# Reciprocal roots of the expert slots: from a table made by one-hot products instead of from behind the gathered row

## Chip, cores and metric

The kernel runs on one core of a Trainium2 chip. The metric is the device time of one execution in microseconds (us). The kernel before takes 2439.97 us, the median of three runs (2438.16 to 2441.03).

## What is computed

One decoder layer in float32 for S = 1024 tokens of D = 2048 channels: RMSNorm, an input projection, three token mixers, an output projection with a residual add (result `x1`), then a second RMSNorm, a two-level router and a mixture of 32 gated MLP experts, and a last RMSNorm. What matters here is the second half, from the reference (cut):

```
h2 = rms_norm(x1, norm_ffn)           # x1 * rsqrt(mean(x1^2) + EPS) * gain
lg = h2 @ router_g_w + b              # 4 groups, top 1
le = h2 @ router_e_w + b              # 8 experts in the group, top 2
y  = (silu(h2[t] @ w1[e]) * (h2[t] @ w3[e])) @ w2[e]     # for each of a token's 2 experts
out = rms_norm(x1 + sum of the two weighted y, norm_final)
```

Here w1 and w3 are 2048 x 512 and w2 is 512 x 2048 for each expert.

## The kernel before

**Two stages.** The mixers and projections run over two halves of 512 tokens. After them the router puts each token into slots of its two experts, and the experts run one after another, 32 items of up to 128 slots. Every product is made of three float32r products (`three`, L1683): the high part of one side by the high part of the other, and the two cross terms, so that each operand exists as a rounded part (`_hi`, made by ScalarE, ACT) and a rest (`_lo`, made by VectorE, DVE).

**What a row carries.** `second_norm` multiplies x1 by the gain only and POOL stores the result to the DRAM tensor `h2_d` (named `h_d` in the profile). The reciprocal root of a token (its RMSNorm factor) is applied later. `root_of_half(h)` computes it for the four tiles of a half and writes it 16 times over into `row_rstd` (L1222); POOL stores these 16 words behind the 2048 words of each row (L685), so rows are ROW = 2064 words, 8256 bytes, long. `logits_of_half` also reads `row_rstd`.

**From the router to slots.** DVE finds the experts (L1463 to L1515). `hot` is a one-hot of the expert for each of 8 tiles and 2 choices; the rank of a token within its expert comes from two products on TensorE (PE, L1897, L1898) and two DVE operations (L1507, L1508). `at_slot` (L1510, stored in the tile `act_hi`) is a one-hot of the rank over the 128 slots. Sixteen products of `at_slot` with `hot_asg` (L1904) give the table of which token sits in which slot of which expert. From it DVE makes the indices `tok_i` and lets POOL start (semaphore `slots`).

**An expert's item.** `gather(i)` on POOL fetches the rows of item i by an indirect DMA into `xg`, in three pieces of 64, 32 and 32 slots; a piece with nothing in it is replaced by a tiny store to `spare_d`. `x_columns(i, q)` on PE transposes a quarter q of the row (4 transposes, L1680) into PSUM bank 2 or 3, `round_x(i, q)` on ACT makes `xT_hi`, `rest_of_x(i, q)` on DVE makes `xT_lo` (L1551). `rest_of_x(i, 0)` first copies word 2048 of the gathered row into `slot_rstd` (L1550), after a wait for `m_hid`, because `hidden` still reads the old value. ACT uses `slot_rstd` as the scale of the silu (`silu_of`, L1048) and DVE uses it in `hidden` (`hid`, L1561). Chunks of the weights (1 MB each, 12 for an item) are loaded by SP's queue into 12 buffers, and `chunks` on ACT and on DVE makes their `w_hi` and `w_lo`.

**Order in the loop.** The order is written by hand. `expert(i)` runs 30 times in a loop and once after it. PE: `up` of chunks 0 to 3 (first matrix of item i + 1), 4 to 7 (second), with `x_columns(i + 2, 0)` and `(i + 2, 1)` behind chunks 6 and 7, then four `down` chunks of item i, with `x_columns(i + 2, 2)` and `(i + 2, 3)` behind the first and second. Before quarter q (2 or 3) PE waits until `xT_lo` of quarter q - 2 is made, as both use one PSUM bank:

```
if q >= 2:
    pe.wait_ge(m_xlo, 4 * i + q - 1)
```

DVE's order in the same item:

```
chunks(place, 3, 10)
hidden(i + 1, turn)
rest_of_x(i + 2, 0)     # copy of the root, then xT_lo
rest_of_x(i + 2, 1)
chunks(place, 10, 11)
rest_of_x(i + 2, 2)
chunks(place, 11, 12)
rest_of_x(i + 2, 3)
chunks(place, 12, 14)
```

POOL waits for `m_xtr` (all four quarters transposed) and for `m_xlo` of the first quarter before it gathers into `xg` again, since the copy at L1550 reads `xg`.

Of the kernel before, what the change touches and what calls it, by code (L numbers as in the profile page):

```python
# [27 lines left out]
P = 128  # L28
# [45 lines left out]
ROW = D + 16  # L74

# [4 lines left out]
def build(nc, x, norm_mix, w_in, pool_w, pool_scale, sgu_ln_g, sgu_ln_b, sgu_w, sgu_b, conv_dw_w,  # L80
# [6 lines left out]
    h2_d = nc.dram_tensor("h2_d", (S, ROW), F32, kind="Internal").ap()  # L87
# [6 lines left out]
    with ctx:  # L94
# [88 lines left out]
        row_rstd = sb("row_rstd", [P, TT, ROW - D])  # L183
# [66 lines left out]

        hot_asg = hot_asg_t[:, :, :, :]
# [7 lines left out]
        xg = sb("xg", [P, ROW])  # L259
# [7 lines left out]
        sb("behind_cum", [P, 48])  # L267
# [80 lines left out]
        r_zero, r_tok = sem("r_zero"), sem("r_tok")  # L348
        r_shift, r_exp, r_hot, r_rank, r_slot, r_table, r_dest = (
# [3 lines left out]
        rstd_stored, listed = sem("rstd_stored"), sem("listed")  # L353
# [12 lines left out]
        e_list, e_tok = sem("e_list"), sem("e_tok")  # L366
# [220 lines left out]
        def _(pool):  # L587
# [38 lines left out]
            for h in range(HALVES):  # L626
# [34 lines left out]
                for n in range(D // BANK):  # L661
# [79 lines left out]
            for i in range(2):  # L741
                if i:
# [9 lines left out]
                              allow_small_or_imprecise_dtypes=True).then_inc(m_zero, 1)  # L752
                    pool.dma_start(gfin[:, :], norm_final.rearrange("(o n) -> o n", o=1).to_broadcast([P, D]))\
# [3 lines left out]
                    pool.wait_ge(m_xlo, 1)  # L757
# [6 lines left out]
            pool.wait_ge(m_xlo, 5)  # L764
# [48 lines left out]
            pool.wait_ge(listed, 2 * NT * 16)  # L813
            for i in range(E - 3, E):
# [7 lines left out]
            with pool.Fori(0, EXTRA) as i:  # L822
                with pool.If(i < n):
# [308 lines left out]
        def _(dve):  # L1132
# [81 lines left out]
            def root_of_half(h):  # L1214
# [5 lines left out]
                if h:  # L1220
                    dve.wait_ge(rstd_stored, 16 * h)
                nc.vector.reciprocal(row_rstd[:, :, :], std[:, 4:8].unsqueeze(2).to_broadcast([P, TT, ROW - D]))\  # L1222
                    .then_inc(r_rstd, 1)

            def logits_of_half(h):
                dve.wait_ge(r_tok, h + 1)
                dve.wait_ge(r_rstd, h + 1)
                do(tt(lg_all[:, h * TT:(h + 1) * TT, :],
                      ps[:, 3, 0:TT * (G + E)].rearrange("p (t n) -> p t n", t=TT),
                      row_rstd[:, :, 0:1].to_broadcast([P, TT, G + E]), ALU.mult))  # L1230
# [278 lines left out]

            tt(at_slot, iota_p[:, :].unsqueeze(1).unsqueeze(1).to_broadcast([P, NT, 2, P]),  # L1510
# [65 lines left out]

            for q in range(4):
                rest_of_x(0, q, first=True)
# [19 lines left out]
            for q in range(4):  # L1598
                rest_of_x(1, q)
            chunks(first_place(), 9, 10)  # L1600

            def expert(i, more):
# [70 lines left out]
        def _(pe):  # L1673
# [234 lines left out]


            def x_columns(i, q):  # L1910
# [6 lines left out]
                by_group = xg[:, 0:D].rearrange("s (p k) -> s k p", k=KD)  # L1917
# [123 lines left out]
```

## Time and profile before

| | |
|---|---|
| median of three runs | 2439.97 us (2438.16 to 2441.03) |
| the profiled execution | 2438.34 us, of which the span from first to last instruction is 2436.7 us |
| mean granted clock of TensorE | 0.978 of full speed |
| busy share of the span | PE 94%, DVE 74%, ACT 55%, POOL 11% |
| from the router's last inputs to the first expert product | 1135 to 1175 us |
| the 32 experts | 1175 to about 2365 us |

Starts are in us from the span's start, durations in us unless marked ns. A busy share says how long an engine worked, not whether anything waited for it; which wait ends last in a stage is read from the waits and from the instructions in order of time. "idle before <-releaser" is how long the engine had stood still before an instruction, and what let it go on.

### The profile page before, as it was taken

The page shows a single profiled execution, that of the slowest core. Times are in us where ns is not written, and L with a number is a line of the kernel's source. Part 1 is how long each engine was busy: PE and PEld are TensorE (multiplying, and loading weights), DVE is VectorE, ACT ScalarE, POOL GpSimd, SP SyncE. Part 2 cuts the span into 40 slices and gives each one's busy share as a digit, 9 for nine tenths or more (in the row PEclk, how much of TensorE's full clock was granted, in tenths as well). Part 3 has the DMA queues.
Part 4 walks back from the last instruction along what each step waited for, and adds up shares of the span by engine and source line. Part 5 has one row for each costly group of instructions (what it writes and reads, how often), then busy time and mean ns, then how long its engine had stood idle before and what let it go on. Part 6 is the DMA issues. An engine that isn't in the chain of part 4 may idle for free.

```text
span 2436.7 us, 31136 instructions
## 1 busy us (share of the span) xinstructions
PE 2285.0 (94%) x10274; PEld 1842.1 (76%) x10274; DVE 1802.7 (74%) x2104; ACT 1338.3 (55%) x1641; POOL 261.2 (11%) x356
## 2 busy tenths in 40 slices
PE   5999999999999999996799999999999999999963
PEld 4888878887888878884577777777777777777751
DVE  4688865345688865324788888888888888888857
ACT  4212253433212253231578878878878878878853
POOL 1000000000000000000112222212211101101110
PEclk9999999999999999997899999999999999999986
DMA  8333325453433323445799999999999999999969
GB/s 255 90 87 103 104 65 188 162 177 112 113 89 101 104 82 114 153 157 212 250 364 351 357 361 386 360 410 366 398 393 369 358 363 370 346 379 370 360 234 382
DMA packets 213321, 608.97 MB, mean 250 GB/s; under 512 B 15272, under 2 KB 130796, under 8 KB 155662
## 3 DMA queue, kind: packets, MB, share of 16 engines
q1 hardware_dynamic: 193390, 538.46, 61.0%
q0 software_dynamic: 19872, 69.75, 9.3%
q8 instruction: 33, 0.54, 0.1%
q14 instruction: 26, 0.21, 0.0%
HBM read 569.44 MB, written 45.56 MB: 252 GB/s over the span
## 4 chain that ended last, share of the span: by engine, by line
PE 87%; DVE 5%; ACT 3%; DMA 2%; issue 2%; SPq 0%; DVEq 0%; POOL 0%; POOLq 0%; ACTq 0%
PE ps L1685 27%; PE ps L1687 27%; PE ps L1686 27%; PE ps L1680 3%; ACT w_hi L1067 1%; DMA raw<-in_w_in 1%; DVE xT_lo L1551 1%; DVE hid L1561 1%; DMA ye_b<-yd 1%; PE ps L1720 1%; DVE raw_more L1645 0%; PE ps L1856 0%; ACT zc L983 0%; DVE act_lo L1247 0%; PE ps L2015 0%
## 5 line engine op out<-in xcount | busy, mean ns | idle before, releaser
L1685 PE MATMUL ps<-w_hi,xT_hi 128*128 128x512 f32 x1024 | 410.0, 400 | 7.3 <-DVE w_lo L1574 5.7
L1687 PE MATMUL ps<-w_hi,xT_lo 128*128 128x512 f32 x1024 | 404.4, 395 | 0.0
L1686 PE MATMUL ps<-w_lo,xT_hi 128*128 128x512 f32 x1024 | 404.3, 395 | 0.0
L1574 DVE TENSOR_TENSOR w_lo<-raw_high,w_hi 128x1024 fp32r<-128x1024 f32 x256 | 307.9, 1223 | 74.0 <-ACT w_hi L1067 72.8
L1144 DVE TENSOR_TENSOR w_lo<-raw,w_hi 128x1024 fp32r<-128x1024 f32 x176 | 208.9, 1220 | 201.5 <-ACT w_hi L852 201.2
L1685 PE MATMUL ps<-act_hi,w_hi 128*128 128x512 f32 x896 | 351.7, 393 | 0.0
L1687 PE MATMUL ps<-act_hi,w_lo 128*128 128x512 f32 x896 | 348.7, 389 | 0.0
L1686 PE MATMUL ps<-act_lo,w_hi 128*128 128x512 f32 x896 | 348.6, 389 | 0.0
L852 ACT ACTIVATE w_hi<-raw 128x1024 fp32r<-128x1024 f32 x176 | 180.6, 1057 | 297.5 <-PE ps L1687 285.3
L1574 DVE TENSOR_TENSOR w_lo<-raw_more,w_hi 128x1024 fp32r<-128x1024 f32 x256 | 310.0, 1222 | 41.3 <-ACT w_hi L1067 37.4
L1574 DVE TENSOR_TENSOR w_lo<-raw,w_hi 128x1024 fp32r<-128x1024 f32 x256 | 307.7, 1222 | 27.2 <-ACT w_hi L1067 22.0
L1067 ACT ACTIVATE w_hi<-raw_more 128x1024 fp32r<-128x1024 f32 x256 | 271.3, 1061 | 100.6 <-PE ps L1687 100.6
L1067 ACT ACTIVATE w_hi<-raw 128x1024 fp32r<-128x1024 f32 x256 | 271.1, 1060 | 69.7 <-PE ps L1687 69.7
L1067 ACT ACTIVATE w_hi<-raw_high 128x1024 fp32r<-128x1024 f32 x256 | 266.2, 1072 | 51.9 <-PE ps L1687 51.9
L1271 DVE SCALAR_TENSOR_TENSOR zc<-zv,chan,zc 128x512 f32<-128x512 f32 x360 | 241.9, 747 | 0.0
L1685 PEld LDWEIGHTS ps<-w_hi,xT_hi 128*128 128x128 f32 x1024 | 192.2, 188 | 52.6 <-issue 7.9
L1687 PEld LDWEIGHTS ps<-w_hi,xT_lo 128*128 128x128 f32 x1024 | 192.0, 187 | 47.5
L1686 PEld LDWEIGHTS ps<-w_lo,xT_hi 128*128 128x128 f32 x1024 | 192.3, 188 | 44.5
L1685 PE MATMUL ps<-w_hi,hT_hi 128*128 128x512 f32 x512 | 211.0, 412 | 3.9 <-DVE hT_lo L1565 3.9
L1687 PE MATMUL ps<-w_hi,hT_lo 128*128 128x512 f32 x512 | 202.8, 396 | 0.0
L1686 PE MATMUL ps<-w_lo,hT_hi 128*128 128x512 f32 x512 | 202.8, 396 | 0.0
L1685 PE MATMUL ps<-w_hi,act_hi 128*128 128x512 f32 x512 | 200.8, 392 | 0.0
(302 smaller groups left out, 3128.3 us busy)
## 6 DMA issues: line engine op xcount, KB each, us to landing
raw<-in_exp_w SPq DMA_DIRECT2D x128, 1024.0 KB, 10.1
raw_more<-in_exp_w SPq DMA_DIRECT2D x128, 1024.0 KB, 9.6
raw_high<-in_exp_w SPq DMA_DIRECT2D x128, 1024.0 KB, 10.2
raw<-in_w_in SPq DMA_DIRECT2D x56, 1024.0 KB, 5.5
raw<-in_w_out SPq DMA_DIRECT2D x32, 1024.0 KB, 5.2
mid<-in_x POOLq DMA_DIRECT2D x8, 1024.0 KB, 5.6
x_d<-mid POOLq DMA_DIRECT2D x8, 1024.0 KB, 5.3
h_d<-mid POOLq DMA_DIRECT2D x8, 1024.0 KB, 5.1
```

The source lines that it names most:

```text
L852: act_fn(w_hi[:, (2 * c + j) % SPLIT, :], raw[:, c % RAW, j * UNIT:(j + 1) * UNIT], ACT.Copy).then_inc(hi_ready, 1)
L1067: act_fn(w_hi[:, (2 * c + j) % SPLIT, :], place.slot(c)[:, j * UNIT:(j + 1) * UNIT], ACT.Copy).then_inc(hi_ready, 1)
L1144: tt(w_lo[:, s, :], raw[:, c % RAW, j * UNIT:(j + 1) * UNIT], w_hi[:, s, :].bitcast(F32), ALU.subtract).then_inc(lo_ready, 1)
L1271: stt(zc[:, j, :], source, w, zc[:, j, :], ALU.mult, ALU.add).then_inc(tap, 1)
L1551: tt(xT_lo[:, 4 * q:4 * q + 4, :], ps[:, 2 + q % 2, :].rearrange("p (k n) -> p k n", k=4), xT_hi[:, 4 * q:4 * q + 4, :].bitcast(F32), ALU. ...
L1561: stt(hid[:, :], ps[:, 1, :], slot_rstd[:, 0:1], silu[:, :], ALU.mult, ALU.mult).then_inc(m_hid, 1)
L1574: tt(w_lo[:, s, :], place.slot(c)[:, j * UNIT:(j + 1) * UNIT], w_hi[:, s, :].bitcast(F32), ALU.subtract).then_inc(lo_ready, 1)
L1680: last = nc.tensor.transpose(ps[:, bank, a * P:(a + 1) * P], source(a), ident[:, :])
L1685: mm(out_, s_hi, m_hi, start=start, stop=False)
L1686: mm(out_, s_hi, m_lo, start=False, stop=False)
L1687: return mm(out_, s_lo, m_hi, start=False, stop=stop)
L1720: last = mm(ps[logit_rows[a % 2], LGB[n], :].rearrange("p (t s) -> p t s", t=TT), rw[:, 4 * n + a, :], x_cols[:, a, :, :], start=a < 2, st ...
```

## The change

The root no longer travels with the row. DVE multiplies `hot` by the token's root (`hot_rstd`, in the tile `zc`), PE multiplies `at_slot` with it in sixteen more products, and the result, a table of slots by experts, is copied to `rstd_tab`. `roots_of(i)` copies column i of it to `slot_rstd`; in the loop it stands behind the last quarter of `xT_lo`. Rows of `h2_d` are 2048 words. The roots are also stored by themselves (four small stores for each half in place of one), for the item loop that only runs when an expert has more than 128 slots.

```diff
-        row_rstd = sb("row_rstd", [P, TT, ROW - D])
+        row_rstd = sb("row_rstd", [P, NT])
...
-                pool.dma_start(h2_d[rows, D:ROW].rearrange("(t p) n -> p t n", p=P), row_rstd[:, :, :])\
-                    .then_inc(rstd_stored, 16)
-
+                for t in range(h * TT, h * TT + TT):
+                    pool.dma_start(rstd_d[t * P:(t + 1) * P, :], row_rstd[:, t:t + 1]).then_inc(rstd_stored, 16)
             for n in (2, 3):
                 pool.wait_ge(h2_stored[n % 2], block_stored(HALVES - 1, n))
-            pool.wait_ge(rstd_stored, 16 * HALVES)
...
+                    pool.wait_ge(r_tab, 1)
                     pool.dma_start(gfin[:, :], norm_final.rearrange("(o n) -> o n", o=1).to_broadcast([P, D]))\
...
                 pool.wait_ge(m_xtr, 4 * i + 8)
-                pool.wait_ge(m_xlo, 4 * i + 5)
...
+                    pool.indirect_dma_start(slot_rstd[:, :], None, rstd_d,
+                                            bass.IndirectOffsetOnAxis(ap=ix_new.bitcast(U32)[:, :], axis=0),
+                                            bounds_check=S - 1, oob_is_err=False).then_inc(e_rooted, 16)
...
-                if h:
-                    dve.wait_ge(rstd_stored, 16 * h)
-                nc.vector.reciprocal(row_rstd[:, :, :], std[:, 4:8].unsqueeze(2).to_broadcast([P, TT, ROW - D]))\
-                    .then_inc(r_rstd, 1)
+                nc.vector.reciprocal(row_rstd[:, h * TT:(h + 1) * TT], std[:, 4:8]).then_inc(r_rstd, 1)
...
+            tt(hot_rstd, hot, row_rstd[:, :].unsqueeze(2).unsqueeze(3).to_broadcast([P, NT, 2, E]), ALU.mult)\
+                .then_inc(r_roots, 1)
             tt(at_slot, iota_p[:, :].unsqueeze(1).unsqueeze(1).to_broadcast([P, NT, 2, P]),
...
-            def rest_of_x(i, q, first=False):
+            def roots_of(i, column):
+
+                if type(i) is not int or i:
+                    dve.wait_ge(m_hid, i)
+                nc.vector.tensor_copy(slot_rstd[:, :], rstd_tab[:, column]).then_inc(m_rstd, 1)
+
+            def rest_of_x(i, q):
                 dve.wait_ge(m_xhi, 4 * i + q + 1)
-                if q == 0:
-                    if not first:
-                        dve.wait_ge(m_hid, i)
-
-                    nc.vector.tensor_copy(slot_rstd[:, :], xg[:, D:D + 1]).then_inc(m_rstd, 1)
...
+            dve.wait_ge(r_tab, 1)
+            do.then(nc.vector.tensor_copy(rstd_tab[:, :], ps[:, 5, 0:E]))
+            roots_of(0, slice(0, 1))
...
                     rest_of_x(i + 2, 3)
+                    roots_of(i + 2, bass.ds(i + 2, 1))
...
+            pe.wait_ge(r_roots, 1)
+            for t in range(NT):
+                for k in range(2):
+                    last = mm(ps[:, 5, 0:E], at_slot[:, t, k, :].bitcast(F32), hot_rstd[:, t, k, :],
+                              start=t == 0 and k == 0, stop=t == NT - 1 and k == 1)
+            last.then_inc(r_tab, 1)
```

The orders that follow are of the issued instructions. First DVE in the experts' loop, around `hidden(i + 1)`; `slot_rstd` is the root of an item's slots, `hid` the hidden row, `raw_more` a weight buffer. Before:

```order
L1574 TENSOR_TENSOR w_lo<-raw_more,w_hi 128x1024 [waits hi_ready]
L1555 REGISTER_ALU
L1561 SCALAR_TENSOR_TENSOR hid<-ps,slot_rstd,silu 128x512 [waits m_htr,m_rstd,unit_done,m_silu]
L1545 ISA
L1550 COPY slot_rstd<-xg 128x1 [waits m_hid,m_xhi]
L1551 TENSOR_TENSOR xT_lo<-ps,xT_hi 128x512
L1545 REGISTER_ALU
L1551 TENSOR_TENSOR xT_lo<-ps,xT_hi 128x512 [waits m_xhi]
```

With the change (its own line numbers), the same place and then the end of the item's quarters:

```order
L1565 SCALAR_TENSOR_TENSOR hid<-ps,slot_rstd,silu 128x512 [waits m_htr,m_rstd,unit_done,m_silu]
L1554 ISA
L1555 TENSOR_TENSOR xT_lo<-ps,xT_hi 128x512 [waits m_xhi]
...
L1555 TENSOR_TENSOR xT_lo<-ps,xT_hi 128x512 [waits m_xhi]
L1551 REGISTER_ALU [waits m_hid]
L1551 COPY slot_rstd<-rstd_tab 128x1
L1577 REGISTER_ALU
L1578 TENSOR_TENSOR w_lo<-raw_high,w_hi 128x1024 [waits hi_ready]
```

The copy with its wait for `hid` left the place between `hid` and the first `xT_lo` and stands behind the fourth `xT_lo`. Next DVE between the router and the first gather, where `zc` holds first the ranks and then the roots of `hot`, and `act_hi` holds `at_slot`. With the change:

```order
L1508 TENSOR_TENSOR zc<-zv,ps 128x512 [waits r_rank]
L1509 TENSOR_REDUCE zv<-zc 128x16 [waits step]
L1511 TENSOR_TENSOR zc<-zv,row_rstd 128x512 [waits step]
L1513 TENSOR_TENSOR act_hi<-iota_p,zv 128x2048
L1515 COPY carry<-ps 128x32
```

L1511 is new; before, `act_hi` followed the reduction. Last PE at the same place, with the change:

```order
L1907 MATMUL ps<-zv,tri 128x256
L1913 MATMUL ps<-hot_asg_t,act_hi 128x32 [waits r_slot]
L1913 MATMUL ps<-hot_asg_t,act_hi 128x32 x15
L1921 MATMUL ps<-zc,act_hi 128x32 [waits r_roots]
L1921 MATMUL ps<-zc,act_hi 128x32 x15
L1689 MATMUL ps<-ident,xg 128x128 [waits m_rows]
```

The sixteen products of L1921 are new; before, the transposes of the first gathered rows followed the table's products.

## Rows read from the trace of the kernel before

**Rows 1.** The page's first line: the span and the count of instructions.

```profile
span 2436.7 us, 31136 instructions
```

**Rows 2.** Busy time by stage: us, each engine's busy (count), PEclk, DMA share, GB/s.

```profile
1600.00:1800.00 200.00, 196.45 (x894) 158.46 (x895) 175.79 (x169) 162.44 (x188) 38.02 (x47) 1.00 1.01 386
```

**Rows 3.** Waits of PE and SP from 1180 to 2320: us in total, times, longest.

```profile
PE ps L1680 <- DVE xT_lo L1551: 21.9, 31, 1.5
...
SPq L471 <- DVE w_lo L1574: 933.6, 370, 7.0
```

**Rows 4.** PE in order of time, one item: start, us, line, tiles [idle <-releaser].

```profile
1525.47 0.40 PE L1687 MATMUL ps<-w_hi,hT_lo 128*128 128x512 f32 x1
1526.55 0.72 PE L1680 MATMUL ps<-ident,xg 128*128 128x128 f32 x4 [0.68 <-DVE xT_lo L1551]
```

**Rows 5.** DVE and ACT in order of time, the same item.

```profile
1524.89 0.75 DVE L1561 SCALAR_TENSOR_TENSOR hid<-ps,slot_rstd,silu 128x512 f32<-128x512 f32 x1
1525.74 0.15 DVE L1550 COPY slot_rstd<-xg 128x1 f32<-128x1 f32 x1
1525.81 1.28 DVE L1551 TENSOR_TENSOR xT_lo<-ps,xT_hi 128x512 fp32r<-128x512 f32 x2
...
1523.62 1.07 ACT L1039 ACTIVATE xT_hi<-ps 128x512 fp32r<-128x512 f32 x2
```

**Rows 6.** DVE in order of time, the item after the loop, which has no copy.

```profile
2334.03 0.74 DVE L1561 SCALAR_TENSOR_TENSOR hid<-ps,slot_rstd,silu 128x512 f32<-128x512 f32 x1
2334.69 5.02 DVE L1574 TENSOR_TENSOR w_lo<-raw_more,w_hi 128x1024 fp32r<-128x1024 f32 x4
```

**Rows 7.** DVE and PE in order of time, where the item's last quarter is done.

```profile
1533.05 1.23 DVE L1574 TENSOR_TENSOR w_lo<-raw_high,w_hi 128x1024 fp32r<-128x1024 f32 x1
...
1535.96 0.39 PE L1685 MATMUL ps<-w_hi,xT_hi 128*128 128x512 f32 x1
```

**Rows 8.** DVE and PE in order of time, from the ranks to the table of slots.

```profile
1149.16 0.69 DVE L1508 TENSOR_REDUCE zv<-zc 128x16 f32<-128x512 f32 x1
1149.88 2.29 DVE L1510 TENSOR_TENSOR act_hi<-iota_p,zv 128x2048 fp32r<-128x2048 f32 x1
...
1152.22 3.59 PE L1904 MATMUL ps<-hot_asg_t,act_hi 128*128 128x32 f32 x16 [3.83 <-DVE act_hi L1510]
...
1160.00 0.17 DVE L1540 TENSOR_TENSOR wts<-zv 128x16 f32<-128x16 f32 x1
```

**Rows 9.** PE's groups by line from 1130 to 1175: busy us, mean ns, idle before.

```profile
L1897 PE MATMUL ps<-zv,ones 128*128 128x288 f32 x2 | 1.3, 765 | 12.5 <-DVEq L1502 12.5
L1728 PE MATMUL ps<-twice,by_expert 128*128 128x36 f32 x8 | 1.1, 282 | 1.5 <-DVE by_expert L1198 1.5
```

**Rows 10.** POOL, PE and DVE in order of time, around the first gather.

```profile
1160.03 1.09 POOL L716 DMA_DIRECT2D spare_d<-ident  x2
1164.78 1.97 PE L1680 MATMUL ps<-ident,xg 128*128 128x128 f32 x8 [8.96 <-POOLq L725]
...
1166.56 0.15 DVE L1550 COPY slot_rstd<-xg 128x1 f32<-128x1 f32 x1 [6.39 <-ACT xT_hi L1039]
1166.75 1.36 DVE L1551 TENSOR_TENSOR xT_lo<-ps,xT_hi 128x512 fp32r<-128x512 f32 x2
```

**Rows 11.** DMA queues: 1160 to 1164, 2347 to 2356, 2364 to 2372: packets, MB, share.

```profile
q0 software_dynamic: 144, 0.50, 54.3%
...
q0 software_dynamic: 160, 0.57, 15.4%
...
q0 software_dynamic: 144, 0.43, 26.0%
```

**Rows 12.** POOL in order of time, the end of the second half.

```profile
1140.78 1.82 POOL L692 MEMSET xg<- 128x2064 f32 x1 [3.79 <-DMA h_d<-row_rstd]
```

**Rows 13.** Busy time by stage, where the experts begin (columns as in rows 2).

```profile
1175.00:1178.40 3.40, 3.23 (x8) 2.58 (x9) 3.40 (x4) 0.23 (x1) 0.00 (x0) 0.50 0.35 70
1178.40:1181.00 2.60, 2.60 (x13) 2.10 (x12) 1.44 (x3) 1.89 (x2) 0.00 (x0) 1.00 1.02 422
```

More of the change, by code:

```diff
@@ L86, in build @@
     x1_d = nc.dram_tensor("x1_d", (S, D), F32, kind="Internal").ap()
-    h2_d = nc.dram_tensor("h2_d", (S, ROW), F32, kind="Internal").ap()
+    h2_d = nc.dram_tensor("h2_d", (S, D), F32, kind="Internal").ap()
+    rstd_d = nc.dram_tensor("rstd_d", (S, 1), F32, kind="Internal").ap()
     yd = nc.dram_tensor("yd", (2 * S, D), F32, kind="Internal").ap()
@@ L249, in build @@
         hot_rank = zc[:, 0, :].rearrange("p (t k e) -> p t k e", t=NT, k=2)
+        hot_rstd = zc[:, 1, :].rearrange("p (t k e) -> p t k e", t=NT, k=2)
         hot_asg = hot_asg_t[:, :, :, :]
@@ L258, in build @@
         part[0] = p2
-        xg = sb("xg", [P, ROW])
+        xg = sb("xg", [P, D])
         xT_hi = sb("xT_hi", [P, KD, P], F32R)
@@ L266, in build @@
         cum = sb("cum", [P, 7, E])
-        sb("behind_cum", [P, 48])
+        rstd_tab = sb("rstd_tab", [P, E])
+        sb("behind_tab", [P, 32])
         raw_more = sb("raw_more", [P, RAW, CHUNK])
@@ L348, in build @@
         r_zero, r_tok = sem("r_zero"), sem("r_tok")
+        r_roots, r_tab = sem("r_roots"), sem("r_tab")
         r_shift, r_exp, r_hot, r_rank, r_slot, r_table, r_dest = (
@@ L352, in build @@
         h2_stored = [sem("h2_stored0"), sem("h2_stored1")]
-        rstd_stored, listed = sem("rstd_stored"), sem("listed")
+        listed, rstd_stored = sem("listed"), sem("rstd_stored")
         list_blank = sem("list_blank")
@@ L365, in build @@
         e_gathered, e_ystored = sem("e_gathered"), sem("e_ystored")
-        e_list, e_tok = sem("e_list"), sem("e_tok")
+        e_list, e_tok, e_rooted = sem("e_list"), sem("e_tok"), sem("e_rooted")
         f_x = [sem(f"f_x{t}") for t in range(NT)]
@@ L756, in _ @@
                     pool.wait_ge(m_xtr, 4)
-                    pool.wait_ge(m_xlo, 1)
                 pool.tensor_copy(ix_tok[:, :], tok_i[:, :, i]).then_inc(m_ix, 1)
@@ L763, in _ @@
             pool.wait_ge(m_xtr, 8)
-            pool.wait_ge(m_xlo, 5)
             pool.tensor_copy(ix_tok[:, :], tok_i[:, :, 2]).then_inc(m_ix, 1)
@@ L813, in _ @@
             pool.wait_ge(listed, 2 * NT * 16)
+            pool.wait_ge(rstd_stored, 16 * NT)
             for i in range(E - 3, E):
@@ L1229, in logits_of_half @@
                       ps[:, 3, 0:TT * (G + E)].rearrange("p (t n) -> p t n", t=TT),
[L1230 removed]
+                      row_rstd[:, h * TT:(h + 1) * TT].unsqueeze(2).to_broadcast([P, TT, G + E]), ALU.mult))
             def next_norm(h, q):
@@ L1575, in chunks @@
                            ALU.subtract).then_inc(lo_ready, 1)
+            dve.wait_ge(r_tab, 1)
+            do.then(nc.vector.tensor_copy(rstd_tab[:, :], ps[:, 5, 0:E]))
+            roots_of(0, slice(0, 1))
             for q in range(4):
-                rest_of_x(0, q, first=True)
+                rest_of_x(0, q)
             dve.wait_ge(m_zero, 5)
@@ L1599, in _ @@
                 rest_of_x(1, q)
+            roots_of(1, slice(1, 2))
             chunks(first_place(), 9, 10)
@@ L1915, in x_columns @@
                     pe.wait_ge(m_xlo, 4 * i + q - 1)
-                by_group = xg[:, 0:D].rearrange("s (p k) -> s k p", k=KD)
+                by_group = xg[:, :].rearrange("s (p k) -> s k p", k=KD)
                 transposes(lambda a: by_group[:, 4 * q + a, :], 2 + q % 2, 4, m_xtr)
```

3 lines of the change are left out of this document (2 added, 1 removed).

## Prediction

> **What bounds the kernel now.** The span is 2436.7 us of the 2438.34 us that the profiled execution took [rows 1]. I read the stages first. In a stretch of the experts' loop TensorE (PE) is busy for 196.45 of 200 us at full clock, while the DMA engines show a share of 1.01 [rows 2]. Both look full, so the busy shares can't say which of them sets the pace; the waits can [rows 3]. SP, which issues the weight loads, stood for 933.6 us waiting until a weight buffer came free: loads wait for the engines and not the other way round. PE has in effect one kind of wait in the loop: 31 times, 21.9 us in all, for `xT_lo` of VectorE (DVE), where it wants PSUM bank 2 back for the third quarter of transposes. So the loop is bound by PE's products plus this one stall in each item, and whatever shortens the chain that ends it shortens each item.
>
> The chain is seen in one item. PE's last product ahead of the stall starts at 1525.47, the transposes at 1526.55, after 0.68 us of idleness [rows 4]. On DVE `hid` starts at 1524.89, the copy of the root at 1525.74, `xT_lo` at 1525.81; ACT's `xT_hi`, the other input, had started at 1523.62 and needed 1.07 us for two, so it is not what was late [rows 5]. The transposes start 0.74 us after `xT_lo` does. The reader is to see that 0.85 us pass from the start of `hid` to the start of the copy though `hid` takes 0.75: the copy waits for `hid` itself. It is a small instruction at the one place of the item where DVE is on the path.
>
> The other place that matters is the way from the router to the first expert, where nothing is overlapped: ranks, `at_slot`, table, index, gather, transposes stand one behind the other [rows 8, 10].
>
> **Part 1: the copy leaves the path, 30 times.** Now `xT_lo` starts 1525.81 - 1524.89 = 0.92 us after `hid`. What it will be without copy and wait is shown by the item after the loop: there the instruction behind `hid` waits for nothing unfinished and starts 2334.69 - 2334.03 = 0.66 us after it [rows 6]. That is 0.26 us earlier. PE has 0.68 us of idleness to give, so all 0.26 reaches it, and 0.42 stays. The loop runs 30 items: 30 x 0.26 = 7.8 us. Bounds: from below only the copy's own share, 1525.81 - 1525.74 = 0.07 us or 2.1 us in all; from above the whole idleness of 0.68 us, which the rest of the chain forbids. I take 0.26, the row of the same instruction with a free successor.
>
> What is late next is the same wait, shorter. The copy's new place is covered: behind it DVE makes `w_lo` at 1533.05, done at 1534.28, and PE first needs that at 1535.96 [rows 7]. The copy costs 0.07 to 0.15 there (`hid` was done 7 us earlier), against 1.68 us of slack. If that cover were gone, the 30 copies would cost 2.1 to 4.6 us.
>
> The Trainium skill ("VectorE: DVE Perf Modes", section "The DRAIN you can't avoid") has it otherwise: the next operation can't issue until the pipe is empty, with or without a semaphore, so only the number of operations counts. By that page the wait costs nothing and part 1 shrinks to its lower bound, 2.1 us; this is a rival below.
>
> **Part 2: one more DVE operation ahead of `at_slot`.** `hot_rstd` has the shape of the ranks' operations, 128x512, of which one takes 0.69 us [rows 8]. `at_slot` waits only for the operation ahead of it, so the new one goes in at 0.61 us (0.69 less the 0.09 by which an unheld successor starts early in rows 6); with a gap like the present one it would be 0.72. All of it is on the path: PE idles 3.83 us for `act_hi` and everything after it moves. Cost 0.6 us.
>
> **Part 3: sixteen products for the roots.** They run behind the table's sixteen, which end at 1152.22 + 3.59 = 1155.81, now 1156.4. The nearest float32 row is L1728: four products of 36 columns in eight pieces, 1.1 us, 0.28 each [rows 9]; sixteen are 4.4 us, done at 1160.8. PE has nothing else to do before the gathered rows come, at about 1164.5. DVE's copies of the table follow its weights of the experts (`wts`, 1160.00, now 1160.6) and must be done before the first `xT_lo`, some 5 us later. Cost nothing; the cover is the gather. PE's new wait for `r_roots` is met earlier than the one for `r_slot` in front of it, and POOL's for the table stands ahead of a load that is wanted only at the end.
>
> **Part 4: rows of 8192 bytes.** In the loop the gather has an item's time to land and hides; POOL's dropped wait for `m_xlo` hides too, since PE's fourth quarter already waited for a later count. The first gather is on the path: POOL's small stores end at 1161.12 and the transposes start at 1164.78 [rows 10]. There queue 0 moved 0.50 MB for 54.3% of 16 engines over 4 us, 34.8 us or 69.5 us a MB; scattered rows of 8192 bytes took 15.4% of 16 x 9 us for 0.57 MB, 38.9 us a MB, in one stretch, and 26.0% of 16 x 8 us for 0.43 MB, 77 us a MB, in another [rows 11]. For 0.50 MB over 16 engines that makes 2.17 us now and between 1.2 and 2.4 after. I take 0.9 us saved, from the first stretch, as the second stands among other small loads; its bounds are -0.25 and 0.95.
>
> The Trainium skill ("DMA: Bandwidth & Descriptors", section "How a descriptor splits into AXI transactions") counts 256-byte transactions: a row of 8256 bytes takes 33 or 34 of them and one of 8192 takes 32. By that the gather's packets shrink by 3 to 6%, an estimate of under 0.15 us, and the sum would be 0.8 us smaller; no run so far shows the two sizes side by side.
>
> **Part 5: small ends.** The copy also leaves the first item: `xT_lo` started 1166.75 - 1166.56 = 0.19 us behind it [rows 10], saved 0.2. DVE's reciprocal shrinks off the path. POOL's four small stores for one, and the shorter memset, end near 1142, where it then waits until 1157: the memset had stood 3.79 us for the store that is now not waited for [rows 12]. In the first half the stores stand ahead of work that is not due. Nothing.
>
> **Sum.** -7.8 + 0.6 - 0.9 - 0.2 = -8.3 us. On the profiled execution that is 2438.34 - 8.3 = 2430.0; it lies 1.6 below the median 2439.97, so I forecast 2431.7 for the median. About 0.2% (4.9 us) is what a measurement of this kernel can tell from no change.
>
> **Rivals.**
> - *DVE drains anyway.* Only the copy's 0.07 us is saved in an item: -2.1 + 0.6 - 0.9 - 0.2 = -2.6, 2437.4. For it: the page above, and that 0.85 for `hid` to the copy is a plain start-to-start gap. Against it: rows 6.
> - *The wait moves or the loads bind.* PE takes back what it gains, at `w_lo` behind the copy or for a weight chunk that lands late, as the DMA share of 1.01 might suggest: loop nothing, sum -0.5, 2439.5. Against it: 1.68 us of slack, and SP's 933.6 us.
> - *The root products hold the transposes (slower).* Float32 products can be dear: the two pieces of L1897 have a mean of 765 ns [rows 9]. At 1.53 us a product sixteen end at 1156.4 + 24.5 = 1180.9, 16.4 us after the rows have come. With the loop's gain that is +8.1, 2448.1. It begins to cost from 0.51 us a product ((1164.5 - 1156.4) / 16) and decides the sign from 1.03. Against it: they have 32 columns and not 288, and L1728 took 0.28.
> - *The clock.* PE runs at half clock (0.50, 1.2 GHz) until 1178.4, 3.2 us into the first expert product's stretch, and at 2.4 GHz after [rows 13]. The new products keep PE busier before. If they bring full clock back before the experts start, the eight products there (3.23 us, where at full clock thirteen took 2.60) save 1.6 us more: 2430.1. If it comes back at the same time as now, while products start 0.5 us earlier, 0.2 us is lost. Either stays in the range.
>
> **Chances.** Forecast, with or without the clock, 0.82; DVE drains 0.08; wait moves or loads bind 0.06; root products 0.04. The forecast's own range is 2428.5 to 2434 (gather and clock bounds, and 1.5 us between executions). The range runs from 2428.0, with all bounds in its favour, to 2437.5, which takes in the draining case and leaves out the last two. Faster by over 0.2% (below 2435.1): 0.84, the forecast and a little of a half-way case; within: 0.12; slower: 0.04.
>
> **What would show it.** Right: 0.66 us from `hid` to `xT_lo` in every item, PE's idleness before the third quarter 0.42 instead of 0.68 and about 14 us instead of 21.9 in all; `act_hi` 0.6 us later behind the reduction; the root products done before the transposes; POOL's wait after the small stores 0.9 us shorter. Wrong: an unchanged 0.92 or 0.85, or a new line in PE's waits for `w_lo` or the roots' products.

## The result, and the profile after

The changed kernel takes 2411.25 us, the median of four runs (2407.24 to 2416.03), beside 2440.5 (2438.16 to 2443.19) for the kernel before: a ratio of 0.9881, 95% interval 0.9859 to 0.9903. It is faster, as forecast, but by 29 us where 8.3 were forecast, and the time lies below the predicted range. The profiled execution is the slowest of the four, 2416.03 us.

From the page and the stretches of the changed kernel: the span, the stretch of the loop of [rows 2], a stretch of the first item and one of the root products, both at half clock, and queue 0 of [rows 11] (MB and share of 16 engines over the whole span; before the change the share was 9.3%).

```profile
span 2414.4 us, 31176 instructions
...
q0 software_dynamic: 20064, 69.56, 9.4%
```
```profile
1600.00:1800.00 200.00, 196.83 (x909) 161.84 (x908) 177.52 (x173) 165.88 (x191) 36.42 (x48) 1.00 1.01 394
...
1207.60:1214.40 6.80, 6.09 (x17) 4.84 (x17) 4.01 (x5) 1.62 (x2) 3.29 (x3) 0.50 0.57 133
...
1158.00:1166.00 8.00, 7.80 (x37) 7.67 (x36) 3.82 (x21) 0.00 (x0) 2.31 (x4) 0.50 0.41 135
```

PE's busy time in 200 us is what it was (196.45, now 196.83), and so is the clock, but 909 instructions fit in where 894 did. The busy share says nothing of this: below, a product is shown as 0.39 to 0.40 us long and the next one starts 0.23 us after it, so the shown products overlap and PE looks equally full at either pace.

The waits of PE, ACT and SP that answer to [rows 3]:

```profile
PE ps L1689 <- DVE xT_lo L1555: 16.0, 31, 1.5
...
ACT w_hi L1071 <- DMA raw<-in_exp_w: 6.8, 8, 2.0
...
SPq L473 <- DVE w_lo L1578: 889.5, 368, 6.9
```

The one wait of PE shrank from 21.9 to 16.0 us, 5.9 of the 22.3 us that the span lost. The rest is in no wait. ACT now stands a few times for a weight chunk that has not landed, and SP still waits about as long for buffers as before (889.5 us, from 933.6).

One item on DVE and on PE, as in [rows 5] and [rows 4]:

```profile
1522.97 0.75 DVE L1565 SCALAR_TENSOR_TENSOR hid<-ps,slot_rstd,silu 128x512 f32<-128x512 f32 x1
1523.63 1.28 DVE L1555 TENSOR_TENSOR xT_lo<-ps,xT_hi 128x512 fp32r<-128x512 f32 x2
```
```profile
1522.14 0.40 PE L1696 MATMUL ps<-w_hi,hT_lo 128*128 128x512 f32 x1
1522.37 0.39 PE L1694 MATMUL ps<-w_hi,hT_hi 128*128 128x512 f32 x1
1522.60 0.39 PE L1695 MATMUL ps<-w_lo,hT_hi 128*128 128x512 f32 x1
1522.83 0.39 PE L1696 MATMUL ps<-w_hi,hT_lo 128*128 128x512 f32 x1
...
1523.51 0.39 PE L1696 MATMUL ps<-w_hi,hT_lo 128*128 128x512 f32 x1
1524.37 0.72 PE L1689 MATMUL ps<-ident,xg 128*128 128x128 f32 x4 [0.47 <-DVE xT_lo L1555]
```

`xT_lo` starts 0.66 us after `hid`, and PE idles 0.47 before the transposes. The starts of the products are 0.23 apart. At two decimals that looks like nothing; the same stretch of the kernel before shows what it was:

```profile
1527.80 0.40 PE L1685 MATMUL ps<-w_hi,hT_hi 128*128 128x512 f32 x1
1528.04 0.39 PE L1686 MATMUL ps<-w_lo,hT_hi 128*128 128x512 f32 x1
...
1529.20 0.40 PE L1685 MATMUL ps<-w_hi,hT_hi 128*128 128x512 f32 x1
1529.44 0.39 PE L1686 MATMUL ps<-w_lo,hT_hi 128*128 128x512 f32 x1
```

Seven steps in 1.64 us there are 234 ns each; six steps in 1.37 us now are 228. Over all products in the loop (start to start, with the same pair of neighbours, 377 to 959 steps of each kind) the median is 233 or 234 ns before and 227 after. The products of the projections start every 227 ns in both kernels. The line, the shapes, the clock and the operands' types are the same.

The way from the router to the first `xT_lo`, as in [rows 8] and [rows 10]:

```profile
1151.68 0.69 DVE L1509 TENSOR_REDUCE zv<-zc 128x16 f32<-128x512 f32 x1
1152.40 0.69 DVE L1511 TENSOR_TENSOR zc<-zv,row_rstd 128x512 f32<-128x512 f32 x1
1153.01 2.29 DVE L1513 TENSOR_TENSOR act_hi<-iota_p,zv 128x2048 fp32r<-128x2048 f32 x1
...
1155.35 3.60 PE L1913 MATMUL ps<-hot_asg_t,act_hi 128*128 128x32 f32 x16 [4.43 <-DVE act_hi L1513]
...
1158.79 7.01 PE L1921 MATMUL ps<-zc,act_hi 128*128 128x32 f32 x32
...
1162.10 1.04 POOL L695 DMA_INDIRECT xg<-h_d,ix_tok  x1 [1.72 <-issue]
...
1163.14 1.09 POOL L716 DMA_DIRECT2D spare_d<-ident  x2
...
1165.84 0.19 DVE L1582 COPY rstd_tab<-ps 128x32 f32<-128x32 f32 x1 [2.54 <-PE ps L1921]
1166.07 0.15 DVE L1551 COPY slot_rstd<-rstd_tab 128x1 f32<-128x1 f32 x1
...
1167.99 1.97 PE L1689 MATMUL ps<-ident,xg 128*128 128x128 f32 x8 [2.18 <-POOLq L725]
...
1169.14 0.60 ACT L1043 ACTIVATE xT_hi<-ps 128x512 fp32r<-128x512 f32 x1 [26.20 <-PE ps L1689]
1169.77 0.69 DVE L1555 TENSOR_TENSOR xT_lo<-ps,xT_hi 128x512 fp32r<-128x512 f32 x1 [3.55 <-ACT xT_hi L1043]
```

The first gather is issued at 1162.10 here. In the kernel before it was issued at:

```profile
1158.98 1.05 POOL L695 DMA_INDIRECT xg<-h_d,ix_tok  x1 [1.73 <-issue]
```

**Where the span went.** Two points divide both executions into three parts: the first and the last start of `hid`. The first lies at 1199.41 before and 1203.13 after (+3.7), the last at 2334.03 and 2311.61, and the end follows it after 102.7 and 102.8. So the part between them lost 1134.62 - 1108.48 = 26.1 us, and 3.7 - 26.1 + 0.1 = -22.3 is the span's difference. An item (start of `hid` to the next) takes 36.80 us before in all 29 full items; after, it takes 35.79 to 35.84 in 27 and 36.27 and 36.85 in two, where weights came late.

**What the profiled execution has on top.** The first item took 33.30 us where it was 31.08 before, and the stretch from 1207.6 at half clock lies in it. And of the 3.7 us by which `hid` starts late, 2.5 were there before the first new step on the path: the reduction starts at 1151.68 and not at 1149.16. Both vary from one execution to the next (in the profiles of this study the reduction starts between 1146.3 and 1151.8, leaving e7 out, and the first item takes 30.5 to 34.2), and they are much of why the four runs lie 8.8 us apart. So I read the loop by its items and the experiments by their medians.

### The profile page after: what moved, and what is told of

Its sections match the earlier page's. It is cut to its first block, busy times and chain, and to the rows that moved or that the text cites. A ratio compares the mean times of both kernels' runs of the same rounds, so it can differ in the third digit from the quotient of the medians.

```text
span 2414.4 us, 31176 instructions
## 1 busy us (share of the span) xinstructions
PE 2273.6 (94%) x10306; PEld 1855.5 (77%) x10306; DVE 1795.5 (74%) x2106; ACT 1337.8 (55%) x1641; POOL 265.1 (11%) x362
## 4 chain that ended last, share of the span: by engine, by line
PE 85%; DVE 5%; DMA 5%; ACT 3%; issue 2%; SPq 0%; DVEq 0%; POOL 0%; POOLq 0%; ACTq 0%
PE ps L1694 26%; PE ps L1696 26%; PE ps L1695 26%; PE ps L1689 3%; DMA raw<-in_exp_w 3%; ACT w_hi L1071 1%; DMA raw<-in_w_in 1%; DMA ye_b<-yd 1%; DVE hid L1565 1%; DVE xT_lo L1555 1%; PE ps L1729 1%; DVE raw_more L1654 0%; PE ps L1865 0%; ACT zc L987 0%; DVE act_lo L1248 0%
## 5 line engine op out<-in xcount | busy, mean ns | idle before, releaser
L1578 DVE TENSOR_TENSOR w_lo<-raw_more,w_hi 128x1024 fp32r<-128x1024 f32 x256 | 309.9, 1223 | 34.2 <-ACT w_hi L1071 23.5
L1578 DVE TENSOR_TENSOR w_lo<-raw,w_hi 128x1024 fp32r<-128x1024 f32 x256 | 304.0, 1223 | 22.0 <-ACT w_hi L1071 13.8
```

The costliest lines, as they stand in the source:

```text
L1578: tt(w_lo[:, s, :], place.slot(c)[:, j * UNIT:(j + 1) * UNIT], w_hi[:, s, :].bitcast(F32), ALU.subtract).then_inc(lo_ready, 1)
```

## The experiments

Steps of an item are given as the median from start to start of `hid`. The two traces left one theory, and one kind of explanation against it. **A, addresses:** `xg` is 64 bytes shorter in each partition, and everything allocated behind it, `xT_hi`, `xT_lo`, `silu`, `hT_hi` and `hT_lo`, moved down by 64 bytes, so PE reads them at another place relative to the weights. `w_hi` starts at byte 57472 - 16384 = 41088 of a partition and `w_lo` at 57472, both 128 after a multiple of 256; `xT_hi` started at 83904 and now starts at 83840, 192 and 128 after one. (Each start is the sum of the sizes of the tiles allocated before.) In the projections PE's other operands are `act_hi` and `act_lo`, which start at 75648 and 108416 in both kernels, 128 after a multiple of 256 like the weights. Below, the offset is (start of `xT_hi` less start of `w_hi`) modulo 256: 64 before, 0 after. **Against it**, something else that comes with the change sets the products' pace: the shorter rows and their gather, or the root's way on DVE and PE. In the expectations A stands for the addresses, and any other letter for one of the theories against them.

All medians of this section in one table (step: start to start of the loop's products; ratio to the kernel before, run on the same chip as the kernel of the row). The experiments ran on three chips, where the kernel before took 2438.85 (e1 to e4), 2439.99 (e5 to e8) and 2438.41 us (e9 to e12).

| kernel | offset | step, ns | item, us | time, us | ratio (95%) |
|---|---|---|---|---|---|
| before | 64 | 233 | 36.80 | 2440.5 | 1 |
| after | 0 | 227 | 35.80 | 2411.25 | 0.9881 (0.9859 to 0.9903) |
| e1 | 128 | 231 to 232 | 36.67 | 2437.26 | 0.999 (0.9981 to 0.9999) |
| e2 | 64 | 233 to 234 | 36.54 | 2432.37 | 0.9964 (0.995 to 0.9977) |
| e3 | 0, hT 64 | 227, hT 234 | 36.01 | 2414.89 | 0.9905 (0.989 to 0.992) |
| e4 | 0 | 227 | 36.14 | 2419.79 | 0.9926 (0.9913 to 0.994) |
| e5 | 0 | 227 | 36.09 | 2421.96 | 0.9935 (0.9916 to 0.9953) |
| e6 | 0 | 227 | 35.83 | 2412.01 | 0.9888 (0.9871 to 0.9904) |
| e7 | 0, w_lo 64 | 231 to 234 | 36.35 | 2443.74 | 1.002 (1.001 to 1.0029) |
| e8 | 32 | 232 to 235 | 36.52 | 2436.23 | 0.9979 (0.997 to 0.9989) |
| e9 | 0 | 227 | 35.13 | 2395.0 | 0.9823 (0.9809 to 0.9836) |
| e10 | 0 | 227 | 35.13 | 2396.34 | 0.9822 (0.9808 to 0.9835) |
| e11 | 0 | 227 | 35.80 | 2406.72 | 0.9872 (0.9857 to 0.9888) |
| e12 | 192 | xT 229, hT 226 to 232 | 36.00 | 2414.92 | 0.9908 (0.9893 to 0.9923) |

### e1: the kernel before, with its tiles moved by 64 bytes the other way

```diff
         xg = sb("xg", [P, ROW])
+        sb("behind_xg", [P, 16])
...
-        sb("behind_cum", [P, 48])
+        sb("behind_cum", [P, 32])
```

> The kernel before with 64 unused bytes put between xg and xT_hi in every partition and 64 taken from the filler behind cum; rows stay 8256 bytes and the copy stays where it was. Theory A (the place of xT and hT in SBUF): with xT_hi at a multiple of 128 bytes, the products of the experts' loop start every 227 ns and no longer every 233, some 4600 of them, so 26 to 28 us less, about 2413; the stall ahead of the third quarter stays near 0.7 us. Theory B (the long rows or the copy from xg slowed the loop by contention): the products stay at 233 ns and the time at 2440.

Almost nothing: 2437.26 us, and steps of 231 to 232 ns instead of 233. A multiple of 128 bytes between the tiles isn't enough, so theory A fell in the form that it was given here. It wasn't dead, since this kernel puts the tiles at 128 and the changed one at 0.

### e2: the changed kernel, with its tiles where the kernel before has them

```diff
         xg = sb("xg", [P, D])
+        sb("behind_xg", [P, 16])
...
-        sb("behind_tab", [P, 32])
+        sb("behind_tab", [P, 16])
```

> The changed kernel with 64 unused bytes between xg and xT_hi, which gives xT and hT the addresses that they had before the change. Theory A: products at 233 ns, time 2434 to 2439, the stall near 0.5 us. Theory B: products at 227 ns, time 2411.

2432.37 us. With no instruction changed, 64 unused bytes take back 21 of the 29 us. This is the change without its accident. One item of it:

```profile
1602.92 0.74 DVE L1566 SCALAR_TENSOR_TENSOR hid<-ps,slot_rstd,silu 128x512 f32<-128x512 f32 x1
1603.59 1.27 DVE L1556 TENSOR_TENSOR xT_lo<-ps,xT_hi 128x512 fp32r<-128x512 f32 x2
...
1639.46 0.74 DVE L1566 SCALAR_TENSOR_TENSOR hid<-ps,slot_rstd,silu 128x512 f32<-128x512 f32 x1
```

The item is 36.54 us, 0.26 under the kernel before: what part 1 had worked out, to the hundredth. The time is 6.5 us under the kernel before on the same chip.

### e3: only hT moved

```diff
         xT_lo = sb("xT_lo", [P, KD, P], F32R)
+        sb("behind_xT", [P, 16])
...
-        sb("behind_tab", [P, 32])
+        sb("behind_tab", [P, 16])
```

> The changed kernel with the 64 bytes between xT_lo and silu, so that silu, hT_hi and hT_lo lie 64 bytes on and xT stays. Theory A in its narrow form (a product is slower when its own stationary tile starts off a multiple of 128 bytes): hT products at 233 ns, xT products at 227, time about 9 us over the changed kernel, 2420. If it is a matter of the whole region (writers, DMA), both kinds change alike or neither does.

The 48 products of an item with `hT` went back to 233 or 234 ns and the 96 with `xT` stayed at 227. The slow pace follows the tile that was moved, in the same item. The item grew by 0.21 us, a little under a third of the 0.74 between e2 and after. The time rose by 3.6 us where about 9 were expected; 30 items by 0.21 are 6.3.

### e4: the changed kernel with the copy back on the path

```diff
                 if more:
+                    roots_of(i + 2, bass.ds(i + 2, 1))
                     rest_of_x(i + 2, 0)
...
-                    roots_of(i + 2, bass.ds(i + 2, 1))
```

> The changed kernel with the copy of the root, with its wait, back between hid and the first xT_lo. If part 1 of the prediction was right in kind, xT_lo starts 0.2 to 0.26 us later behind hid in each of 30 items and the time rises by 6 to 8 us, to 2418. If the operation behind hid starts no sooner without the wait, the rise is at most 2 us.

2419.79 us, 8.5 more than the changed kernel, where 6 to 8 were expected. An item takes 36.14, so the place of the copy is worth 0.34 us an item here:

```profile
1629.50 0.74 DVE L1565 SCALAR_TENSOR_TENSOR hid<-ps,slot_rstd,silu 128x512 f32<-128x512 f32 x1
1630.38 0.15 DVE L1551 COPY slot_rstd<-rstd_tab 128x1 f32 x1
1630.49 1.29 DVE L1555 TENSOR_TENSOR xT_lo<-ps,xT_hi 128x512 fp32r<-128x512 f32 x2
```
```profile
PE ps L1689 <- DVE xT_lo L1555: 25.7, 31, 1.5
```

`hid` to `xT_lo` is 0.99 us, against 0.66 where nothing waits for `hid`, and PE's wait is 25.7 us against 16.0. That it is the wait, and not the copy as such, is seen where the same copy stands in the changed kernel, with `hid` long done:

```profile
1530.12 0.68 DVE L1555 TENSOR_TENSOR xT_lo<-ps,xT_hi 128x512 fp32r<-128x512 f32 x1
1530.72 0.15 DVE L1551 COPY slot_rstd<-rstd_tab 128x1 f32 x1
```

There the copy starts 0.60 us after the start of an operation of 0.68, so 0.08 before its end. In e4 it starts 0.88 after the start of a `hid` of 0.74, so 0.14 behind its end. The wait costs 0.22 us, and the copy itself puts `xT_lo` off by another 0.11.

### e5: the kernel before, with its tiles at offset 0

```diff
         xg = sb("xg", [P, ROW])
+        sb("behind_xg", [P, 48])
...
-        sb("behind_cum", [P, 48])
```

> The kernel before with 192 unused bytes between xg and xT_hi: rows stay 8256 bytes and the copy stays, but xT and hT begin 256 bytes past where the changed kernel has them. 64 bytes had brought only 231.5 ns (item 36.67). Theory A2: what counts is the offset within 256 bytes, in itself or against w_hi and w_lo, which begin at 128 within 256 as the changed kernel's xT and hT do; then the products start every 227 ns, an item takes 35.9 to 36.1 us and the time is 2412 to 2417. Theory B (rows or copy): 233 ns and 2439.

The mirror of e2: rows of 8256 bytes, root in the row, copy on the path, and 2421.96 us. One item:

```profile
1632.84 0.74 DVE L1561 SCALAR_TENSOR_TENSOR hid<-ps,slot_rstd,silu 128x512 f32<-128x512 f32 x1
1633.68 0.15 DVE L1550 COPY slot_rstd<-xg 128x1 f32<-128x1 f32 x1
1633.76 1.28 DVE L1551 TENSOR_TENSOR xT_lo<-ps,xT_hi 128x512 fp32r<-128x512 f32 x2
...
1668.92 0.74 DVE L1561 SCALAR_TENSOR_TENSOR hid<-ps,slot_rstd,silu 128x512 f32<-128x512 f32 x1
```

`hid` to `xT_lo` is 0.92 us as in [rows 5], and the item is 36.09 instead of 36.80, 0.71 less. Over 30 items that is 21.3 us; the time shows 18, and in the profiled execution five items took longer (36.37 to 39.24, together 6.6 us more than five median items). e2 and e5 together settle it: the addresses give 0.71 to 0.74 us an item with either way of carrying the root, and taking the copy off the path gives 0.26 to 0.29 at either offset.

### e6: everything in the changed kernel moved by 64 bytes

```diff
+        sb("first", [P, 16])
         raw = sb("raw", [P, RAW, CHUNK])
```

> The changed kernel with 64 unused bytes ahead of the first tile that is allocated here, so that raw, w_hi, w_lo, xT, hT and all else move together. If the offset between the stationary tiles (xT, hT) and the moving ones (w_hi, w_lo) counts: 227 ns, items of 35.8, time 2411. If the place itself counts: 233 ns in the loop and also in the projections ahead of it, items of 36.5, time over 2445.

227 ns and 2412.01 us, as the changed kernel. With everything moved by 64 bytes alike nothing changed, so what counts is the place of the tiles relative to each other.

### e7: only w_lo moved

```diff
+        sb("before_w_lo", [P, 16])
         w_lo = sb("w_lo", [P, RAW, CHUNK], F32R)
+        sb("behind_w_lo", [P, 48])
```

> The changed kernel with w_lo alone moved by 64 bytes (and 192 more behind it, so that what follows keeps its place within 256). If a moving read slows the load of the next stationary tile that goes on beside it, only the step from the product with w_lo to the one behind it becomes 233 ns and the other two stay at 227: a third of 6 ns in the loop, +9 us, and as much again for each product of the projections, where the two tiles change places. If it is not a matter of such pairs, either no step changes or all do.

Had the expectation held, only the step behind the product with `w_lo` would have become slower. In the loop all did, to 231 to 234 ns. In the projections where a part of the weights is the stationary operand, the step behind the product with `w_lo` did stand out, with 236 ns, but the other two took 228 and 229 instead of 227; in the remaining projections all three took 231 to 233. Products whose own two operands lie at offset 0 (`w_hi` by `xT_hi`) are slow too, so it isn't the pair of one product alone that counts. That it is the tile of a neighbouring product is the likely reading, and not shown. 2443.74 us is slower than the kernel before: the first `hid` came at 1217.91, where it came at 1203.13 in the changed kernel, and that much was lost before the experts (the first gather is issued at 1177.73 instead of 1162.10).

### e8 and e12: offsets of 32 and of 192 bytes

```diff
         xg = sb("xg", [P, D])
+        sb("behind_xg", [P, 8])
...
-        sb("behind_tab", [P, 32])
+        sb("behind_tab", [P, 24])
```

(e12: 48 words there, and `rstd_tab` moved behind the other tiles to make room.)

> The changed kernel with 32 unused bytes between xg and xT_hi. 64 bytes gave 233 ns. If the grain is 64 bytes or more, 32 bytes leave 227 ns and 2411 us; if it is 32 bytes or less, the products slow to 231 to 234 ns and the time rises by 18 to 30 us.

> The changed kernel with xT and hT 192 bytes further on against w_hi and w_lo. Measured so far: 0 and 256 bytes 227 ns, 32 bytes 233 to 235, 64 bytes 233, 128 bytes 232. If only a common offset within 256 bytes is free, 231 to 235 ns again, items near 36.5 and 2430 to 2436; if 64 bytes was a special case of an odd multiple, the same; 227 ns would say that the period is not 256.

32 bytes are enough for the slow pace (232 to 235 ns, 36.52 us an item). 192 bytes cost least of those tried: 229 ns with `xT`, 226, 230 and 232 with `hT`, 36.00 us an item. That is neither the 231 to 235 nor the 227 of the expectation. So the cost isn't the same on both sides of 0: 64 bytes above it the step is 233 ns, and 64 below it (192 within 256) 229.

### e9: xT_lo ahead of hid

```diff
-                hidden(i + 1, turn)
                 if more:
                     rest_of_x(i + 2, 0)
                     rest_of_x(i + 2, 1)
+                hidden(i + 1, turn)
```

> The changed kernel with rest_of_x(i + 2, 0) and (i + 2, 1) ahead of hidden(i + 1) on DVE, where ACT has xT_hi ready in time. If the stall ahead of the third quarter is the only thing left between PE and full work, it vanishes and an item takes 35.2 to 35.4 us in place of 35.8: 12 to 16 us less, 2396 to 2400. If the weight loads are now the bound, PE and ACT wait for landed chunks instead and the time stays within 5 us of 2411.

```profile
1549.48 1.23 DVE L1578 TENSOR_TENSOR w_lo<-raw_more,w_hi 128x1024 fp32r<-128x1024 f32 x1 [0.16 <-ACT w_hi L1071]
1550.63 1.28 DVE L1555 TENSOR_TENSOR xT_lo<-ps,xT_hi 128x512 fp32r<-128x512 f32 x2
1551.83 0.74 DVE L1565 SCALAR_TENSOR_TENSOR hid<-ps,slot_rstd,silu 128x512 f32<-128x512 f32 x1
```
```profile
1551.17 0.39 PE L1696 MATMUL ps<-w_hi,hT_lo 128*128 128x512 f32 x1
1551.39 0.69 PE L1689 MATMUL ps<-ident,xg 128*128 128x128 f32 x4
```
```profile
PE ps L1689 <- DVE xT_lo L1555: 1.9, 2, 1.5
...
ACT w_hi L1071 <- DMA raw<-in_exp_w: 13.8, 11, 2.9
```

The transposes now follow the last product after 0.22 us, where it was 0.86, and the stall is gone in all but a few items: 35.13 us an item, 2395.0 us, the fastest kernel here. Four items took 36.09 to 38.45, all between 1500 and 1700 us, with ACT 13.8 us at weights that had not landed (6.8 in the changed kernel). That doesn't show that the loads bind next: in the same stretch e6, with the changed kernel's items, has four long ones too (36.10 to 37.41) and ACT waits 12.7 us, e11 with those items has none, and SP waits 856 us for buffers in e9 (1180 to 2280). What makes weights late there is open.

### e10: e9, with hot_rstd made behind at_slot

```diff
-            tt(hot_rstd, hot, row_rstd[:, :].unsqueeze(2).unsqueeze(3).to_broadcast([P, NT, 2, E]), ALU.mult)\
-                .then_inc(r_roots, 1)
             tt(at_slot, iota_p[:, :].unsqueeze(1).unsqueeze(1).to_broadcast([P, NT, 2, P]),
...
+            tt(hot_rstd, hot, row_rstd[:, :].unsqueeze(2).unsqueeze(3).to_broadcast([P, NT, 2, E]), ALU.mult)\
+                .then_inc(r_roots, 1)
```

> The last kernel and hot_rstd made behind at_slot instead of ahead of it. at_slot starts right behind the reduction again, the 0.6 us of part 2 go, and the root products, now waiting for an operation made beside the table's products, still end before the transposes. 0.6 us under the last kernel at most, not told by the times; the gaps in the trace tell.

2396.34 beside 2395.0 us. `at_slot` now starts 0.72 us behind the reduction instead of 0.61 behind `hot_rstd`, 1.33 behind the reduction, so 0.6 us should have come back. The time can't show that little: within each kernel the runs lie 4 to 6 us apart. The trace shows it:

```profile
1151.76 0.69 DVE L1509 TENSOR_REDUCE zv<-zc 128x16 f32<-128x512 f32 x1
1152.48 2.29 DVE L1511 TENSOR_TENSOR act_hi<-iota_p,zv 128x2048 fp32r<-128x2048 f32 x1
...
1161.58 1.04 POOL L695 DMA_INDIRECT xg<-h_d,ix_tok  x1 [1.72 <-issue]
```

From the reduction to the issue of the first gather it is 9.82 us here, as in the kernel before (1158.98 - 1149.16), and 10.42 in the changed kernel (1162.10 - 1151.68) and in e9. So the new operation costs 0.60 us on the path, as part 2 has it, and this order takes it off. The root products still end before the transposes, before which PE idles 2.10 us.

### e11: rows of 8256 bytes in the changed kernel

```diff
+ROW = D + 16
...
-    h2_d = nc.dram_tensor("h2_d", (S, D), F32, kind="Internal").ap()
+    h2_d = nc.dram_tensor("h2_d", (S, ROW), F32, kind="Internal").ap()
...
-        xg = sb("xg", [P, D])
+        xg = sb("xg", [P, ROW])
+        sb("behind_xg", [P, 48])
...
+                pool.dma_start(h2_d[rows, D:ROW].rearrange("(t p) n -> p t n", p=P),
+                               ones[:, 0:64].rearrange("p (t n) -> p t n", t=TT)).then_inc(tail_stored, 16)
```

> The changed kernel with rows of 8256 bytes again, in DRAM and in the gather, with 192 unused bytes behind xg so that xT and hT keep their place within 256 bytes; the 16 words behind each row are filled from a constant tile and used by nobody. If the row's length is indifferent, items stay at 35.8 us, the wait for the first gather at 5.8 to 5.9 us from its issue and the time at 2411 (within 4). If short rows were worth something, the first gather takes up to 1 us longer, or items go long because weights land late.

The rows are long and their last 16 words are ones that nothing reads; the tiles stay at offset 0 (`rstd_tab` moved behind them to make room). 2406.72 us with the changed kernel's item of 35.80, and 5.78 us from the issue of the first gather to the transposes: it isn't the rows, and their length costs nothing that can be measured.

## Why the prediction was wrong

**The step that failed: PE's products were taken as unchanged.** The prediction says that the loop is bound by PE's products plus one stall in each item. Its sum then has a term for the stall and none for the products: their time, the larger part of what bounds the loop, was put at no change without a reason, and the lower end of its range, "with all bounds in its favour", has no room for it either. No part and no rival had it. The runs show in its place that the change made the products faster. The diff shortens a tile in the middle of the allocation, four operands of PE (`xT_hi`, `xT_lo`, `hT_hi`, `hT_lo`) moved with it by 64 bytes, and 144 products in an item start 5 to 6 ns sooner after one another. Measured, that is 0.71 to 0.74 us an item (e5, e2), 21 to 22 us over 30 items, 2.6 times the 8.3 us that were forecast for everything. That the tiles came to lie at offset 0 is luck: no part of the prediction aimed at it, and nearly three quarters of the gain come from it. The trace of before had the clue: the same form of instruction at the same clock took 227 ns in the projections and 233 in the loop.

**Part 1, right.** Forecast 0.66 us from `hid` to `xT_lo` and 0.26 an item; seen 0.66, and 0.26 in e2. Between e5 and after it is 0.29, and 0.34 against e4, whose copy reads another tile. The forecast of about 14 us for PE's wait came out at 16.0. The Trainium skill ("VectorE: DVE Perf Modes", section "The DRAIN you can't avoid") says that the next operation doesn't start before the pipe is empty and that a semaphore costs nothing extra, but also: "A next op that is not held starts earlier". The prediction took its rival from the first half alone. The traces agree with the sentence quoted, and not with a semaphore that costs nothing: behind a `hid` of 0.74 us an operation that waits for nothing unfinished starts after 0.66, one that waits for `hid` after 0.84 to 0.88.

**Part 2, right.** `hot_rstd` to `at_slot`: 1153.01 - 1152.40 = 0.61 us, 0.6 forecast, and 0.60 by e10.

**Part 3, right in its effect, wrong in its size.** The sixteen products took 7.01 us, 0.44 each, where L1728 gave 0.28 and 4.4 in all. The price was read at another clock: the row of L1728 lies in a stretch at a granted clock of 1.00, and the root products ran at 0.50.

```profile
1132.60:1133.80 1.20, 1.08 (x8) 0.97 (x8) 1.17 (x1) 0.00 (x0) 0.00 (x0) 1.00 1.03 430
```

No run has the root products at full clock, so how much of the 0.16 us is the clock isn't shown. They ended at 1165.80, and PE still idled 2.18 us before the transposes, where the forecast had 1164.5 - 1160.8 = 3.7 us.

**Part 4, missed.** 0.9 us was forecast for the first gather. From its issue to the transposes it took 1167.99 - 1162.10 = 5.89 us, and 5.80 before; over all fourteen profiles 5.78 to 5.94 with long rows and 5.76 to 5.98 with short ones. The share of 16 engines that queue 0 used over the span is 9.4%, from 9.3%. The two later stretches of [rows 11] both moved rows of 8192 bytes and still came out at 38.9 and 77 us a MB, so what differs between such stretches isn't the length of a row; besides, their rows are stores of an expert's output (`yd<-yb`) and not gathers. I took the one that favoured the change. The Trainium skill ("DMA: Bandwidth & Descriptors", section "How a descriptor splits into AXI transactions") has a descriptor split into transactions of 256 bytes, each from a multiple of 256 bytes. By that page I estimate 32 for a row of 8192 bytes and 33 for one of 8256, if the tensor itself starts at such a multiple (34, which the prediction allowed too, doesn't come up then), so 3% of the prediction's 2.17 us, under 0.1. By the runs no difference can be told, and the page's is smaller than their spread of 0.2 us, so they agree with it as far as they go.

**Part 5, right.** The first `xT_lo` follows straight behind ACT, which is done at 1169.74, at 1169.77; the copy was done at 1166.22.

**The sum put together again.** Parts 1 to 5 with what was measured are -7.8 + 0.6 + 0 - 0.2 = -7.4 us. e2, which is the change without the addresses, is 6.5 us under the kernel before (ratio 0.9964, 0.995 to 0.9977). Its 2432.37 lies close to the forecast 2431.7, but that is in part luck, as 0.9 us of the forecast are of part 4, of which no run shows anything.

**The rivals.** That DVE drains anyway is out (e4 and the copy's row beside it). That the wait moves or the loads bind is out: PE waits for `w_lo` once in the changed kernel's loop, for 0.3 us. ACT's waits for weights are new in the changed kernel, and from profile to profile they differ too much (for chunks in `raw` 1.3 us in e11 and 16.1 in e5) to say what an item's length does to them. The root products came 2.18 us short of holding the transposes. The clock did cost in the profiled execution, in the first item and not where the rival had put it; the first item took 30.5 us in e4, e6 and e11, which have the root products, and 33.8 in e1, which has none, so the runs don't tie it to the change.

**What is open.** The runs show that the offset between PE's operands within 256 bytes sets the products' pace, that of the offsets tried 0 is fastest, 32, 64 and 128 slow and 192 between. They don't show which accesses meet, why 192 is cheaper than 64, or why in e7 products with both operands at 0 are slow too; other engines and DMA read and write the same memory in the loop, and I made no kernel in which they are silent.

## What to carry to other kernels

Where a change alters the size of a tile, list the addresses of all tiles behind it before and after, and compare the start-to-start step of the same product in two places of the trace; if it differs at the same clock, the layout has something to give. To find what a change is worth by itself, put unused bytes where it took some away. And a small operation that waits for the one in front of it cost its neighbours more than its own duration here (0.26 to 0.34 us for one of 0.15), so move it away from the place that PE waits for. Before a price is taken from a row, compare the granted clock there with that of the place where it will be paid.

## What the hardware showed that I had not expected

- The float32r product of 128x128 by 128x512 steps at 227 ns or at 231 to 235 ns, at the same granted clock of 1.00, by the offset of its operands within 256 bytes: 21 us or 0.9% of this kernel.
- Sixteen float32 products of 32 columns took 7.01 us at a granted clock of 0.50, 0.44 us each; four of 36 columns took 1.08 us at 1.00, 0.27 each.
- DVE's operation on 8 elements in the router (L1491 after, L1490 before) took 0.15 us in the six profiles in which POOL's memset of `xg` started later, and 0.42 to 1.52 us in the eight in which it ran beside it. In each of those it ended 0.02 to 0.03 us after the memset did, so the memset seems to hold it, though all the DVE operations around it pass. No experiment moved the memset. In the changed kernel, POOL and DVE:

```profile
1143.31 1.80 POOL L692 MEMSET xg<- 128x2048 f32 x1 [3.38 <-issue]
```
```profile
1143.67 1.47 DVE L1491 TENSOR_SCALAR zv<-zv 128x8 f32<-128x8 f32 x1
```
